# Modulation units moved between VectorE and TensorE, and past the mLSTM's output product

**Trace summary.** One profiled execution on the slowest core, in us unless ns is written; L12 is line 12 of the kernel. 1 busy time (PEld: TensorE's weight loads), 2 busy tenths in 40 slices (PEclk: granted clock), 3 DMA queues, 4 the chain that ended last, 5 costly groups with the idle time before them and its releaser, 6 DMA issues. The chain is left out here.

```text
span 1528.0 us, 20898 instructions
## 1 busy us (share of the span) xinstructions
PE 1458.8 (95%) x8225; PEld 1261.3 (83%) x8225; DVE 1135.8 (74%) x1245; ACT 769.4 (50%) x806; POOL 4.1 (0%) x7
## 2 busy tenths in 40 slices
PE   3998999999999997999999999999999999999999
PEld 3876799899798886878887888787787778799997
DVE  6888687876778764888988888988787677555544
ACT  1534333333463553767677677764566443443332
POOL 0000000000000000000000000000000000000000
PEclk9999999999999996999999999999999999999999
DMA  9776378877665470899998998982544335445652
GB/s 322 252 295 228 119 251 281 300 260 247 205 223 166 167 240 22 289 327 319 349 335 296 350 336 304 343 296 84 172 161 167 133 112 165 138 153 169 210 164 103
DMA packets 198424, 345.72 MB, mean 226 GB/s; under 512 B 11633, under 2 KB 90065, under 8 KB 193233
## 3 DMA queue, kind: packets, MB, share of 16 engines
q1 hardware_dynamic: 190592, 339.76, 64.5%
q10 hardware_dynamic: 7760, 4.97, 1.1%
HBM read 343.65 MB, written 1.05 MB: 226 GB/s over the span
## 5 line engine op out<-in xcount | busy, mean ns | idle before, releaser
L2000 DVE TENSOR_TENSOR wlo<-raw,whi 128x2048 fp32r<-128x2048 f32 (+2 forms) x220 | 480.0, 2192 | 163.2 <-ACT whi L637 159.4
L637 ACT ACTIVATE whi<-raw 128x2048 fp32r<-128x2048 f32 (+2 forms) x220 | 403.5, 1837 | 360.2 <-PE ps L1256 243.0
L1254 PE MATMUL ps<-whi,AH 128*128 128x512 f32 (+1 forms) x816 | 321.6, 394 | 9.0 <-DVE wlo L2000 6.0
L1256 PE MATMUL ps<-whi,AL 128*128 128x512 f32 (+1 forms) x816 | 312.2, 383 | 0.0
L1255 PE MATMUL ps<-wlo,AH 128*128 128x512 f32 (+1 forms) x816 | 312.0, 382 | 0.0
L1254 PE MATMUL ps<-AH,whi 128*128 128x256 f32 x896 | 256.3, 286 | 2.2 <-DVEq L2100 1.5
L1255 PE MATMUL ps<-AL,whi 128*128 128x256 f32 x896 | 254.8, 284 | 0.0
L1256 PE MATMUL ps<-AH,wlo 128*128 128x256 f32 x896 | 254.7, 284 | 0.0
L1254 PEld LDWEIGHTS ps<-whi,AH 128*128 128x128 f32 x816 | 153.8, 188 | 48.2 <-DVE wlo L2000 15.6
L1256 PEld LDWEIGHTS ps<-whi,AL 128*128 128x128 f32 x816 | 153.5, 188 | 28.1
L1254 PEld LDWEIGHTS ps<-AH,whi 128*128 128x128 f32 x896 | 173.3, 193 | 3.6 <-DVEq L2100 1.8
(11 more groups left out here) (324 smaller groups left out, 1519.5 us busy)
## 6 DMA issues: line engine op xcount, KB each, us to landing
raw<-in_ada_w SPq DMA_DIRECT2D x48, 1024.0 KB, 5.4
raw<-in_w_in SPq DMA_DIRECT2D x26, 1024.0 KB, 4.9
raw<-in_moe_w_up SPq DMA_DIRECT2D x24, 1024.0 KB, 6.7
raw<-in_h_w_in SPq DMA_DIRECT2D x16, 1024.0 KB, 5.5
raw<-in_moe_w_gate SPq DMA_DIRECT2D x16, 1024.0 KB, 7.1
raw<-in_moe_w_down SPq DMA_DIRECT2D x16, 1024.0 KB, 5.7
acc<-in_moe_w_down SPq DMA_DIRECT2D x16, 1024.0 KB, 7.3
raw<-in_m_w_in SPq DMA_DIRECT2D x12, 1024.0 KB, 5.7
```

The costliest lines, as they stand in the source:

```text
L637: act.activation(whi[:, h, 0:n], raw_at[s][:, 0:n], ACT.Copy).then_inc(w_hi, 1)
L1254: pe.matmul(o, sh, mh, start=first, stop=False)
L1256: return pe.matmul(o, sl, mh, start=False, stop=last)
L2000: dve.tensor_tensor(wlo[:, h, 0:n], raw_at[s][:, 0:n], whi[:, h, 0:n].bitcast(fp), ALU.subtract)\
```

**Timings so far.**

- time, median of 3: 1531.88 us (1529.24 to 1533.62)
- the profiled execution: time 1529.77 us, span 1528.0 us
- busy share of the span: PE 95%, PEld 83%, DVE 74%, ACT 50%
- DMA: 345.72 MB, mean 226 GB/s
- mean granted clock of TensorE: 0.98

**Reference program.**

```python
cond = jax.nn.silu(c)                                   # c: (1, 1024)
for layer in range(DEPTH):
    mod = (cond @ ada_w[layer] + ada_b[layer])[:, None, :]      # ada_w: (2, 1024, 6144)
    shift1, scale1, gate1, shift2, scale2, gate2 = jnp.split(mod, 6, axis=-1)
    hn = rmsnorm(x, norm1_w[layer]) * (1 + scale1) + shift1
    y = mlstm_mixer(hn, ...)          # layer 0; hn @ w_in, conv, heads, head norm, gate, @ w_out
    x = x + gate1 * y
    hn = rmsnorm(x, norm2_w[layer]) * (1 + scale2) + shift2
    y = swiglu(hn, ...)               # layer 0
    x = x + gate2 * y
```

**Modification.** Two things change. First, of the eight units behind shift1 and scale1, PE multiplies the units 2, 5 and 7 itself, each with 16 matmuls of one column (the unit's block of 128 columns as the weights, `cond` as the one moving column), into PSUM columns next to the column sums; DVE still counts them in their order, and one reduction adds the four groups of 16 columns. Second, the four units of scale2 leave the head loop: they are loaded behind the output product's weights, DVE takes one of them between its two weight units and the second half's features and three after those features, PE takes the column sums behind the whole product instead of in its middle, and DVE reads them after the normalisation. The PSUM pairs of this stage are taken in a new order, so that the first half's transposes stand ahead of the wait for the gate rows.

```diff
-M_SLOTS = ("a", "aw", "a", "aw", "a", "aw", "w", "", "")
+M_SLOTS = ("a", "aw", "", "w", "", "w", "w", "", "")
...
+PE_ADA = (2, 5, 7)
...
             for k in range(KT):
                 ada_unit(w, 0, 0, k)
+                if k in PE_ADA:
+                    w.free_at[(w.slot - 1) % w.depth] = (ada_pe, PE_ADA.index(k) + 1)
...
             for unit in units[taken:]:
                 unit()
+            for m in range(4):
+                ada_two(w, 0, 4 * D, m)
...
+            act.wait_ge(mod_set, 2)
             second_half(scl, mod[:, 2, :])
...
+            def ada_unit(n):
+
+                k = PE_ADA[n]
+                pe.wait_ge(raw_full[k % N_RAW], 16 * (k // N_RAW + 1))
+                for f in range(16):
+                    o = ps[:, ada_bank, 16 * (n + 1) + f:16 * (n + 1) + f + 1]
+                    ins = pe.matmul(o, raw_at[k % N_RAW][:, 128 * f:128 * (f + 1)], cond[:, k:k + 1], start=True, stop=True)
+                ins.then_inc(ada_pe, 1)
+
+            pe.wait_ge(cond_set, 1)
+            ada_unit(0)
             pe.wait_ge(rows_in, 11 * 16)
...
             transposes(w)
             pe.wait_ge(ones_set, 1)
-            pe.wait_ge(ada_used, 5)
-            keep_busy(w, 6)
-            pe.wait_ge(ada_used, 6)
-            keep_busy(w, 6)
+            ada_unit(1)
+            keep_busy(w, 4)
             pe.wait_ge(ada_used, 7)
-            keep_busy(w, 4)
-            pe.wait_ge(ada_used, 8)
             ada_cols(ada_bank, 0, acc[:, 0, :], 0, 16).then_inc(ada_sum, 1)
+            ada_unit(2)
             keep_busy(w, 9)
...
             head_banks = pair(w), pair(w)
-            sum_bank = pair(w)
-            first_bank = pair(w)
...
             normed_half(0)
+            first_bank = pair(w)
+            pe.wait_ge(ps_free, PAIR_HEADS)
             keep_busy(w, 7, first_bank)
...
             normed_half(1)
+            m_unit(w, first_bank, 4, 4, KT)
+            m_unit(w, second_bank, 4, 4, KT, by_tile=True)
+
             pe.wait_ge(ada_used, 20)
+            sum_bank = pair(w)
             ada_cols(sum_bank, 0, acc[:, 1, :], 1024, 8)
             ada_cols(sum_bank, 8, acc[:, 2, :], 0, 8).then_inc(ada_sum, 1)
-            m_unit(w, first_bank, 4, 4, KT)
-            m_unit(w, second_bank, 4, 4, KT, by_tile=True)
-
-            transposes(w, 12)
+            transposes(w, 8)
...
-            for k in range(KT):
-                ada_unit(w, acc[:, 0, :], k)
-                if k == 1:
+            def ada_elsewhere(w):
+
+                dve.wait_ge(ada_used, w.ada)
+                dve.wait_ge(ada_pe, PE_ADA.index(w.ada) + 1)
+                dve.sem_inc(ada_used, 1)
+                w.ada += 1
+
+            for k in range(KT - 1):
+                if k in PE_ADA:
+                    w.next_raw()
+                    ada_elsewhere(w)
+                else:
+                    ada_unit(w, acc[:, 0, :], k)
+                if k == 4:
...
-                if k == 3:
                     normalise(X)
+            w.next_raw()
...
             take(M_BEFORE[0:1])
             dve.wait_ge(ada_sum, 1)
-            columns(w, 0, 0, 0)
+            ada_elsewhere(w)
+            bank = bank_of(w)
+            sums = ps[:, bank, 0:16 + 16 * len(PE_ADA)].rearrange("p (g f) -> p f g", f=16)
+            two = mod[:, 0:2, :].rearrange("p a k -> p (a k)")
+            both(dve.tensor_reduce(two, sums, AX.X, ALU.add), mod_sum, 1)
+            free(w, dve.tensor_tensor(two, two, adab[:, 0:16], ALU.add))
...
             los(w, 2)
+            ada_two(w, acc[:, 2, 0:D], 0)
             features_low(w, vec[:, V_MNORM:V_MNORM + 8], (1,))
+            for m in range(1, 4):
+                ada_two(w, acc[:, 2, 0:D], m)
...
-            dve.wait_ge(ada_sum, 3)
-            columns(w, 2, 0, 24)
-
...
             out_matrix(w, ffn_start, 1, units=(3, 4), ready=2)
 
+            normalise(X, True)
+            dve.wait_ge(ada_sum, 3)
+            columns(w, 2, 0, 24)
             norm_scale(mod[:, 3, :], vec[:, V_NORM2:V_NORM2 + 8])
-            normalise(X, True)
+            dve.sem_inc(mod_set, 1)
             to_features(w, scl, mod[:, 2, :])
```

More of the change, by code:

```diff
@@ L130 @@
 M_BEFORE = "wwaawwwwwwawawaa"
-M_SLOTS = ("a", "aw", "a", "aw", "a", "aw", "w", "", "")
+M_SLOTS = ("a", "aw", "", "w", "", "w", "w", "", "")
 M_HALVES = ((0, 1), (2,), (3,), (4,), (5,), (6,), (7,), ())
 M_STREAM = M_BEFORE + "".join(M_SLOTS)
-assert M_STREAM.count("a") == 12 and M_STREAM.count("w") == 14
+assert M_STREAM.count("a") == 8 and M_STREAM.count("w") == 14
+PE_ADA = (2, 5, 7)
 def m_bank_s(h):
@@ L291, in build @@
         w_used = sem("w_used")
-        ada_used = sem("ada_used")
+        ada_used, ada_pe = sem("ada_used"), sem("ada_pe")
         ada_sum, gate_in, late_gate = sem("ada_sum"), sem("gate_in"), sem("late_gate")
@@ L314, in build @@
         mem_in, sum_clear = sem("mem_in"), sem("sum_clear")
-        half_set, hn_half, mod_set = sem("half_set"), sem("hn_half"), sem("mod_set")
+        half_set, hn_half, mod_set, mod_sum = sem("half_set"), sem("hn_half"), sem("mod_set"), sem("mod_sum")
         head_out = sem("head_out")
@@ L531, in _ @@
                     ada_unit(w, 0, 1, w.ada - 8)
-                elif kind == "a":
-                    ada_two(w, 0, 4 * D, w.ada - 16)
                 else:
@@ L925, in _ @@
             his(w, 2)
+            skip_raw(w, 4)
             features_high(vec[:, V_MNORM:V_MNORM + 8], (1,))
@@ L2251, in _ @@
                     dve.tensor_scalar(vec[:, V_MNORM:V_MNORM + 8], vec[:, V_MNORM:V_MNORM + 8], 0.5, None, ALU.mult)
-                if k == 3:
                     normalise(X)
+            w.next_raw()
             def take(order):
                 for kind in order:
-                    if kind == "a" and w.ada < 16:
+                    if kind == "a":
                         ada_unit(w, acc[:, 1, :], w.ada - 8)
-                    elif kind == "a":
-                        ada_two(w, acc[:, 2, 0:D], w.ada - 16)
                     else:
```

**Estimate beforehand.** PE was taken as the limit, with no idle time from 50 to 140 us. 1531.9 + 6 (beginning) - 3.5 (output product) = 1534.4 us, range 1527.5 to 1541.5; faster 0.18, same 0.44, slower 0.38.

**Outcome.** The kernel now needs 0.77% more time.

The kernel became slower: 1543.99 us in the median (1538.69 to 1545.29) against 1530.56 us (1525.43 to 1533.62) of the kernel before in the same comparison, a ratio of 1.0077 with a 95% interval of 1.0054 to 1.0100, so 8 to 15 us. The profiled execution took 1538.69 us, 8.9 us more than the profiled one of before. The traces explain that difference; the three other runs of the changed kernel took 5 to 7 us more, which no trace covers.

A forecast was written before the change was run, and what follows sets the result against it.

The forecast's parts named there:

- the sum of the beginning: Up to the modulation: chain ending at 43.0 us plus 0.4 for a reduction, 1 to 2 for lower clock; taken as +6 us.
- the direction of both parts: Whole change: the beginning loses 6 us, the output product gains 3.5 us.
- the size of the second: Output product: second half's residual moves from 186.06 to about 182.5 us, -3.5 us; first product starts some 4 us earlier.
- the queueing: Output product: DVE does three pairs there (7.7 us) and the FFN loads queue behind them, reducing the gain.
- the transposes were held in place: Beginning: the chain starts from transposes ending at 27.4 us, as before the change (27.37 us).
- the price of unit 7: Beginning, behind the column sums: PE's 16 matmuls for unit 7 add 4.4 us.
- lower clock for the whole chain: Beginning: more one-column matmuls, which a lower clock follows (0.80 in 40 to 50 us), cost an estimated 1 to 2 us.
- unit 5 gains nothing: Beginning: PE does unit 5 behind the transposes in 4.4 us; DVE passes it only afterwards, then adds unit 6 (2.4 us).
- the delay passes on whole: From first product to end: PE has no idle time from 50 to 140 us, so a delay arrives nearly whole.

**Why the prediction was wrong.**

**The main cause.** Three one-column units on PE cost more than they save DVE, and everything behind the modulation waits for them. The step that failed is the sum of the beginning: it was forecast to lose 6 us and lost 10.9 us up to the modulation. With this part of the change alone the kernel took 1547.2 us instead of 1531.5 (ratio 1.0111, interval 1.0086 to 1.0135). With the output product's part alone it took 1525.9 us (0.9968, 0.9955 to 0.9980). In the profiled executions the modulation was ready 10.9 us later (49.95 against 39.05 us), the first head's weights 12.1 us later, and the output product gave about 3.5 us back.

**Right: the direction of both parts, and the size of the second.** The prediction held that the beginning loses and that the output product gains 3.5 us. The product alone brought the first FFN product forward by 3.9 us (194.17 against 198.08), the features by 3.7 and the second half of the residual by 3.1 (183.00 against 186.06); the timed runs gained 4.9 us by the ratio. Its first matmul came 4.6 us earlier, where some 4 were forecast, and the FFN's first load went out at 167.98 us instead of 142.55, which is the queueing that was to eat up part of the gain. In part the size is luck: by the last head 2.2 us were gained already (141.42 against 143.66 us), where the forecast put little.

**Wrong: the transposes were held in place.** The prediction let the transposes end at 27.4 us as before and began its chain there. It left PE's unit 2 out. That unit's data came at 13.55 us and PE worked on it for 6.96 us; DVE, which passes the units in order, stood idle for 8.69 us, normalised the tokens 4.3 us later, and the transposes started at 28.29 instead of 23.99 us. With the wait in order taken away, and nothing else, tokens and modulation came 2.8 us earlier (47.16). The other 1.5 us are left without that wait: the change also put the normalisation behind unit 4 instead of unit 3. In the time the 2.8 us are not shown (ratio 1.0057, 1.0036 to 1.0077, against 1.0077, 1.0054 to 1.0100).

**Wrong: the price of unit 7.** It stood in the sum with 4.4 us, and with 1 to 2 us of lower clock for the whole chain. Behind the column sums it took 6.97 us, at a granted clock of 0.50 (1.2 GHz); unit 5, at 1.00 (2.4 GHz), took 3.77 us. The weight loads fill such a unit (PEld busy 6.80 of 6.80 us), and they went at nearly half the pace at half the clock. Unit 7 also holds one of three buffers until 49.48 us. With the unit put back on DVE the next load went out at 40.60 us, and the first FFN product came 4.6 us earlier although the modulation gained only 2.1; the ratio was 1.0037 instead of 1.0077. That the buffer explains the rest of the 4.6 us is argued and not shown.

**Right, but for another reason: unit 5 gains nothing.** The sum had PE's unit 5 in the place of DVE's work. Indeed DVE stood idle for 6.70 us while PE finished transposes and unit; the start of the sums kept the 4.3 us of delay and added 0.3 (38.88 against 34.27 us).

The terms by the trace: +4.3 up to the transposes (2.8 for the wait for unit 2, 1.5 for the place of the normalisation), +0.3 up to the sums, -0.6 for sums that ran at 2.4 GHz to their end (3.73 against 4.37 us), +6.8 from the sums' end to unit 7's, +0.1: 10.9 us. From there to the first head 1.2 us came on top; PE waited 1.8 us on the way, until 89.03 us, for the low part of a weight unit, a wait that neither the kernel before has nor the one with unit 7 back on DVE. The forecast had +6 for all of this.

**Wrong in part: the delay passes on whole.** The forecast let a delay of the first product reach the end nearly whole, since PE was never idle from 50 to 140 us. With the beginning alone the delay grew instead, from 11.1 us at the modulation to 11.7 at the first FFN product and 14.8 at the end of the profiled execution. PE waited 2.5 us between 215 and 300 us for the low parts of weight units, and in the kernel before not at all.

**The half pace can't be bought off at one place.** With 12 matmuls that nobody reads ahead of unit 2 this unit took 3.63 us instead of 6.96, so its pace came from PE having been idle before. But then the sums fell to half the clock (6.83 us instead of 3.73), and the time stayed (ratio 1.0070 against 1.0077). The Trainium skill says in "TensorE: Matmul & The Clock Gate", Part 1, that the throttled clock is the default state and that activity releases it; unit 2's 6.96 and 3.63 us agree.

**What stays open.** The profiled execution of the changed kernel was the fastest of its four; the others took 5 to 7 us more, and with unit 7 alone on PE the runs spread from 1529 to 1542 us. No trace shows where these runs lost time. So of the 11.8 us by the ratio the traces account for 8.9. What they do show is that the delay can grow by 3 us behind the first FFN product (without the wait in order from 5.8 us there to 9.0 at the end). Whether the runs differ in that place is open.

**What to carry to other kernels.**

Work that is moved to an engine with idle time is free only if that time lies before the work's consumers; here two of three units landed between the transposes, the sums and the modulation, on the chain that everything waits for. Where a shared order of buffers or counts makes one engine pass the other's item, the wait belongs in the sum, and so does the buffer that is held meanwhile.

**What the runs showed of the hardware.**

- In the trace of the changed kernel the clock has its first entry at 32.0 us, so for unit 2, from 13.55 us on, there is none, although the windows print 1.00. Its 32 weight loads took 6.96 us there, the pace of a granted clock of 0.50 (6.97 us). After 12 matmuls the entries begin at 11.4 us, and the same loads took 3.63 us at a granted clock of 1.00.
- Behind a unit of one-column matmuls that had run at 2.4 GHz the granted clock fell to 0.50: from 35.5 us in the changed kernel, though the 256-column matmuls of `keep_busy` had begun. With unit 2 warmed up it fell from 31.9 us on, during unit 5, and then covered sums and unit 7 alike.
